# GpSimd sends the rotary rows of the cache pages, SyncE the latent rows, with page numbers read eight at a time

**Profile.** One profiled execution on the slowest core, in us unless ns is written; L12 is line 12 of the kernel. 1 busy time (PEld: TensorE's weight loads), 2 busy tenths in 40 slices (PEclk: granted clock), 3 DMA queues, 4 the chain that ended last, 5 costly groups with the idle time before them and its releaser, 6 DMA issues.

```text
span 2684.2 us, 54325 instructions
## 1 busy us (share of the span) xinstructions
PE 2520.8 (94%) x20379; PEld 2450.0 (91%) x20379; DVE 1647.9 (61%) x2621; ACT 1101.7 (41%) x1515; POOL 254.5 (9%) x339
## 2 busy tenths in 40 slices
PE   5989978999999999997889889978999999999998
PEld 5988978999999999997879668978999999999997
DVE  5889567664566556656863445467664566556654
ACT  4367444443343334434532323344443344334433
POOL 1033130000000000013120000130000000000012
PEclk8999989999999999998997989889999999999999
DMA  6544544555555555554532631444555555555552
GB/s 210 183 131 141 177 137 142 179 180 180 174 178 188 181 181 179 179 181 117 154 101 94 173 94 48 133 133 144 178 179 183 173 177 188 184 180 178 178 184 71
DMA packets 435810, 425.57 MB, mean 159 GB/s; under 512 B 37308, under 2 KB 424468, under 8 KB 435432
## 3 DMA queue, kind: packets, MB, share of 16 engines
q1 hardware_dynamic: 432088, 415.63, 48.8%
q0 software_dynamic: 3200, 6.06, 0.7%
q10 hardware_dynamic: 432, 2.66, 0.3%
HBM read 420.86 MB, written 3.95 MB: 158 GB/s over the span
## 4 chain that ended last, share of the span: by engine, by line
PE 81%; DVE 8%; issue 4%; SPq 3%; POOL 2%; ACT 1%; DMA 0%; DVEq 0%; POOLq 0%; ACTq 0%
PE acc L1577 25%; PE acc L1578 25%; PE acc L1579 25%; DVE f L1266 2%; DVE lo L1044 2%; DVE ssum L1056 1%; SPq L573 1%; SPq L570 1%; SPq L571 1%; PE mis L1901 1%; DVE xnl L1073 1%; ACT hi L720 1%; PE mis L1900 1%; POOL aa L639 0%; POOL aa L637 0%
## 5 line engine op out<-in xcount | busy, mean ns | idle before, releaser
L1044 DVE TENSOR_TENSOR lo<-raw,hi 128x1024 fp32r<-128x1024 f32 x752 | 908.3, 1223 | 811.7 <-ACT hi L720 810.8
L720 ACT ACTIVATE hi<-raw 128x1024 fp32r<-128x1024 f32 x752 | 786.1, 1055 | 908.7 <-PE acc L1579 907.1
L1577 PE MATMUL acc<-xnh,hi 128*128 128x264 f32 x3664 | 1056.4, 288 | 64.6 <-issue 29.8
L1579 PE MATMUL acc<-xnh,lo 128*128 128x264 f32 x3664 | 1052.4, 287 | 0.0
L1578 PE MATMUL acc<-xnl,hi 128*128 128x264 f32 x3664 | 1051.0, 287 | 0.0
L1577 PEld LDWEIGHTS acc<-xnh,hi 128*128 128x128 f32 x3664 | 703.4, 192 | 70.5 <-issue 47.0
L1578 PEld LDWEIGHTS acc<-xnl,hi 128*128 128x128 f32 x3664 | 703.8, 192 | 0.3
L1579 PEld LDWEIGHTS acc<-xnh,lo 128*128 128x128 f32 x3664 | 699.0, 191 | 0.0
L1577 PE MATMUL acc<-hh,hi 128*128 128x264 f32 x2112 | 601.7, 285 | 0.0
L1579 PE MATMUL acc<-hh,lo 128*128 128x264 f32 x2112 | 601.6, 285 | 0.0
L1578 PE MATMUL acc<-hl,hi 128*128 128x264 f32 x2112 | 600.5, 284 | 0.0
(11 more groups left out here) (302 smaller groups left out, 2033.1 us busy)
## 6 DMA issues: line engine op xcount, KB each, us to landing
raw<-in_w_ffn_g SPq DMA_DIRECT2D x192, 512.0 KB, 4.4
raw<-in_w_ffn_u SPq DMA_DIRECT2D x192, 512.0 KB, 3.6
raw<-in_w_ffn_d SPq DMA_DIRECT2D x192, 512.0 KB, 4.2
raw<-in_w_rg_in SPq DMA_DIRECT2D x64, 512.0 KB, 5.0
raw<-in_w_rg_o SPq DMA_DIRECT2D x32, 512.0 KB, 4.2
raw<-in_w_mla_o SPq DMA_DIRECT2D x32, 512.0 KB, 3.4
cpage_h<-in_cache_kv_latent SPq DMA_DIRECT2D x48, 256.0 KB, 2.5
raw<-in_w_dkv SPq DMA_DIRECT2D x8, 512.0 KB, 3.7
```

What stands on the lines that cost most here:

```text
L720: act.activation(hi[:, c % SPLIT, :, 0:n], raw[:, c % RAW, :, 0:n], ACT.Copy).then_inc(s.hi_ready, 1)
L1044: dve.tensor_tensor(lo[:, c % SPLIT, :, 0:n], raw[:, c % RAW, :, 0:n], hi[:, c % SPLIT, :, 0:n].bitcast(F32), ALU.subtract).then_inc(s.lo_ ...
L1577: pe.matmul(out, wh, xh, start=start, stop=False)
L1579: return pe.matmul(out, wl, xh, start=False, stop=stop)
```

**Starting point.**

| | us |
|---|---|
| median of 3 runs | 2687.05 |
| lowest and highest | 2679.49, 2691.43 |
| the profiled execution, its time | 2686.01 |
| its span | 2684.2 |

**Computes.**

```python
DEC_BATCH, PAST_LEN, PAGE_SIZE = 8, 1024, 128
N_HEADS, KV_LORA, ROPE_DIM = 16, 512, 64

def sample_attention(q_lat, q_rope, c_new, kr_new, c_past, kr_past):
    s_past = (jnp.einsum('bqhc,bkc->bhqk', q_lat, c_past).astype(jnp.float32)
              + jnp.einsum('bqhr,bkr->bhqk', q_rope, kr_past).astype(jnp.float32)) * ATTN_SCALE
    s_new = ...
    p = jax.nn.softmax(jnp.concatenate([s_past, s_new], axis=-1), axis=-1)
    return (jnp.einsum('bhqk,bkc->bqhc', p[..., :past], c_past)
            + jnp.einsum('bhqk,bkc->bqhc', p[..., past:], c_new))

# in reference():
    c_past = cache_kv_latent[page_table].reshape(dbsz, -1, KV_LORA)
    kr_past = cache_k_rope[page_table].reshape(dbsz, -1, ROPE_DIM)
```

**Modification.** The rotary rows are issued by GpSimd, after it has sent the middle outputs, and signal semaphores of their own. SyncE issues the latent rows only. Both read the eight page numbers of a batch in one call before they wait for room. TensorE waits for the latent rows before it turns a page, and for the rotary rows of two pages before it turns these.

```diff
+        s.key_in = [[sem(f"key_in{n}_{g}") for g in range(PAGES)] for n in range(3)]
...
+        def page_numbers(engine_type, b):
+
+            return nc.values_load_multi_w_load_instructions(
+                ptab[0:1, PAGES * b:PAGES * b + PAGES], engines=[engine_type], min_val=0, max_val=PHYS - 1)[1]
...
             def pages(b):
 
+                numbers = page_numbers(mybir.EngineType.SP, b)
                 if b >= 3:
                     sp.wait_ge(s.s_out, b - 2)
-                for g in range(PAGES):
-                    page = sp.value_load(ptab[0:1, PAGES * b + g:PAGES * b + g + 1], min_val=0, max_val=PHYS - 1)
+                for g, page in enumerate(numbers):
                     sp.dma_start(page_rows(b, g), ccache[ds(page, 1), :, :].rearrange("a k c -> k (a c)"))\
-                        .then_inc(s.page_in[b % 3][g], 16)
-                    sp.dma_start(kpage[:, b % 3, g, :], kcache[ds(page, 1), :, :].rearrange("a k c -> k (a c)"))\
                         .then_inc(s.page_in[b % 3][g], 16)
...
+            kcache = I["cache_k_rope"]
+            pool.wait_ge(s.ptab_in, 16)
+            pool.wait_ge(s.chunk_used, C_UK)
+            for b in range(NB):
+                numbers = page_numbers(mybir.EngineType.Pool, b)
+                if b >= 3:
+                    pool.wait_ge(s.s_out, b - 2)
+                for g, page in enumerate(numbers):
+                    pool.dma_start(kpage[:, b % 3, g, :], kcache[ds(page, 1), :, :].rearrange("a k c -> k (a c)"))\
+                        .then_inc(s.key_in[b % 3][g], 16)
             squares(2, G_MO)
...
-                    pe.wait_ge(s.page_in[b % 3][g], 32 * (b // 3 + 1))
+                    pe.wait_ge(s.page_in[b % 3][g], 16 * (b // 3 + 1))
...
                 for e in range(2):
                     g = 4 * r + 2 * e
+                    for k in range(2):
+                        pe.wait_ge(s.key_in[b % 3][g + k], 16 * (b // 3 + 1))
                     last = pe.transpose(acc[3][:, P * e:P * e + P],
                                         kpage[:, b % 3, g:g + 2, :].rearrange("p g d -> p (g d)"), ident)
```

More of the change, by code:

```diff
@@ L561, in _ @@
                 chunk(C_UK + u, rows4(I["w_uk"].rearrange("c h d -> c (h d)"), 0, 256 * u))
-            kcache = I["cache_k_rope"]
             ccache = I["cache_kv_latent"]
             def pages(b):
+                numbers = page_numbers(mybir.EngineType.SP, b)
                 if b >= 3:
                     sp.wait_ge(s.s_out, b - 2)
-                for g in range(PAGES):
-                    page = sp.value_load(ptab[0:1, PAGES * b + g:PAGES * b + g + 1], min_val=0, max_val=PHYS - 1)
+                for g, page in enumerate(numbers):
                     sp.dma_start(page_rows(b, g), ccache[ds(page, 1), :, :].rearrange("a k c -> k (a c)"))\
-                        .then_inc(s.page_in[b % 3][g], 16)
-                    sp.dma_start(kpage[:, b % 3, g, :], kcache[ds(page, 1), :, :].rearrange("a k c -> k (a c)"))\
                         .then_inc(s.page_in[b % 3][g], 16)
```

**Estimate beforehand.** SyncE's issue was taken to bound page turning, with TensorE the limit after the change. Seven batches at 12.1 instead of 13.6 us save about 10.5 us, all reaching the end: 2676.5 us, range 2667 to 2686.

**After the run.** Run time went down by 0.52%.

The changed kernel takes 2670.68 us, the median of 20 runs (2667.8 to 2676.94), against 2685.62 us for the kernel before, the median of 20 runs (2677.57 to 2692.69). The ratio is 0.9948, with a 95% interval of 0.9941 to 0.9955: 14 us less (12 to 16).

A forecast was written before the change was run, and what follows sets the result against it.

The forecast's parts named there:

- That the issue of SyncE bound the stage, and that GpSimd beside it wouldn't: Page turning: SyncE's issue sets 13.6 us a batch; after the change perhaps 6, with GpSimd's 6 to 9 beside it.
- The strongest way to a slower kernel: Rotary pages on GpSimd at 2 us each, batches at 16 us, end some 10 us later, 2697 us; slower: 0.07.
- TensorE's own pace, 12.1 us a batch: Page turning after the change: TensorE and its copies become the limit, 11.8 us busy plus 0.3 of waits a batch.
- 0.3 us of waits: Page turning on TensorE: time per batch for waits on copies and softmax, added to 11.8 us busy.
- the forecast 10.5: Page turning, seven batches: 7 x (13.6 - 12.1), about 10.5 us gained.
- That all of it arrives at the end: Everything after page turning hangs on TensorE and moves ahead by as much as the stage gains, about 10.5 us.
- a gain within 0.5%: Whole kernel: time changes by no more than 0.5%, chance 0.62.

**Why the prediction held, and where its sum was off.**

**The main cause.** Of 14 us gained, the source is that SyncE no longer issues the rotary rows: it had sent both kinds of rows of a page, with a number read in between, at 13.6 us for a batch of eight pages, while TensorE can turn and use a batch in 11.29 us. With the rotary rows moved to GpSimd, under semaphores of their own, and each page number still read by itself, the kernel took 2670.06 us (ratio 0.9946, 0.993 to 0.9962), the same as with the full change (2670.68, ratio 0.9948), and the stage of page transposes fell from 98.9 to 81.4 us in both. Reading eight page numbers at a time isn't needed for it; alone, without the move, it brings the stage to 88.1 us and the kernel to 2673.62 us, with SyncE still the limit at 11.6 us a batch. The separate semaphores, by which TensorE waits for the two kinds of rows one after the other, weren't tried alone; the two issues of a page lay 0.52 us apart, so an estimate is that they bring a page forward by about that much once and don't change the pace at which pages come.

**That the issue of SyncE bound the stage, and that GpSimd beside it wouldn't: right.** The prediction was 6 us a batch for SyncE and 6 to 9 for GpSimd, so that TensorE becomes the limit; the trace has 6.8 for SyncE, and for GpSimd 4.62 us of issue plus about 2.5 of reading. In the changed kernel GpSimd waits 6.7 us a batch for room. The strongest way to a slower kernel, 2 us for a rotary page on GpSimd, didn't come: even with single reads a page took 1.13 us. Its price, an end 10 us later than before, was also too high: GpSimd had room for the fourth batch at 1484.92 us, and five batches at 16 us from there end at about 1565 us, where the last rotary rows of the kernel before were issued (1565.80); this is an estimate.

The reading of eight numbers begins with one load that took 0.53 us on SyncE (0.58 on GpSimd); the rest of its 2.6 us, about 0.25 us for each number, goes into registers. A single number cost 0.57 us between two issues (1.09 from issue to issue, less 0.52), of which its load took 0.27 us, so eight at a time save less than half. The Trainium skill, "DMA: Bandwidth & Descriptors", Latency and other measured facts, gives such a load a floor of about 600 ns. The trace doesn't agree: with eight numbers the load is a little below it, and with one number it took 0.27 us on SyncE and 0.29 us on GpSimd.

**TensorE's own pace, 12.1 us a batch: the step that was mis-sized.** The prediction took the share of busy time in a stretch where TensorE waited for pages (12.11 of 14 us), made 11.8 us a batch of it, and added 0.3 us of waits. The changed kernel does a batch in 11.29 us with no wait at all. So the busy time read where TensorE starved contained half a microsecond per batch that the same instructions don't need when their pages are there. A part of it shows in the transposes: four behind a wait counted 0.66 us in the kernel before (first line, from the timeline), while sixteen in a row count 1.90 us up to the next instruction in the changed one (second line, from the chain), 0.48 for four; with the 13 such waits in seven batches that is an estimated 0.3 us a batch, and the rest stays open.

```profile
1483.76 0.66 PE L1808 MATMUL acc<-kc,cpage_h 128*128 128x128 f32 x4 [0.87 <-DMA kpage<-in_cache_k_rope]
```

```profile
1486.76 1.90 PE acc L1821 x16
```

The weight loads don't have this surplus: 8.48 us of 14 before, which is 8.2 for a batch of 13.6 us, and 8.33 in a whole batch after. But they don't give the pace either, as they fill only 8.33 of the 11.29 us of a batch in which TensorE has no gap. The Trainium skill, "Perfetto Trace Analysis", Identifying the Most-Contended Engine, says that matmul busy time is no good measure of TensorE's headroom and points to the weight loads; here the first half agrees (0.5 us off in 11.8), while by the weight loads a quarter of the full batch would have looked free. With 11.29 us the sum of seven batches would have been 7 x (13.6 - 11.29) = 16 us instead of the forecast 10.5; the trace shows 17.5 for the stage.

**That all of it arrives at the end: missed.** The prediction let everything behind the stage move ahead by as much as the stage shrank, and its sum had no term for the end of the program. From the last page to the last output's landing the kernels run alike (1114.6 us before, 1114.7 after), so the gain passes through whole. But all engines drain and meet at the end, and GpSimd's drain grew from 6.80 to 11.21 us with its 64 more DMAs. Before, it ended 0.6 us behind SyncE's; now it ends 5.0 us behind and holds the program. With 64 small DMAs added to GpSimd in the kernel before and nothing else changed, the drain took 10.07 us and the kernel was slower, at a ratio of 1.0021 (1.0008 to 1.0034). So 17.5 - 4.4 = 13.1 us remain of the stage's gain, within the measured 12 to 16. The two misses, 7 us too little for the stage and 4.4 us too much for the end, had opposite signs; that 10.5 us came as near to 14 as it did is in part luck. The prediction also held a gain within 0.5% for twice as likely as a larger one (0.62 against 0.31); the measured 0.52% (0.45 to 0.59) lies on that border.

**What stays open.** In the profiled execution the stage begins 4.2 us earlier than before. That isn't SyncE's relief: with the reading alone changed it begins 71.0 us after GpSimd's last output issue (1397.06 to 1468.1), as in the kernel before (1398.83 to 1469.9), and with only small DMAs added to GpSimd it begins 67.3 us after it (1399.65 to 1466.9), as in the changed kernel (1398.41 to 1465.7); with the rotary rows moved and single reads it is 67.2 us (1398.17 to 1465.4). TensorE's mean granted clock between 1420 and 1440 us was 0.83 with the reading changed and 0.78 in the kernel before, 0.90 with the small DMAs and 0.87 in the changed kernel. Each of these is one profile, and the clocks differ already at 1340 to 1360 us (0.83 and 0.83, 0.66 and 0.68 in the same order), before anything that differs has run. Whether it is chance wasn't tried; the 13.1 us that the stage and the drain leave lie in the measured interval without it.

**What to carry to other kernels.**

Where a queue issues many dynamic DMAs one after another, set its microseconds per tile (number read plus each issue) against the consumer's; two queues, or reading the numbers in one go, pays only until the consumer is the limit, and beyond that the second remedy adds nothing. Read an engine's own pace from a stretch where it doesn't wait, and not from the busy share of a stretch in which it starves; the weight loads alone don't give it. When DMAs move to GpSimd, look at the end of the trace too: its drain grows with them, and counts once it outlasts the last output.

**What the runs showed of the hardware.**

- GpSimd's drain at the end was 6.80 us in the kernel before and with SyncE alone sending, 11.21 us with 64 rotary DMAs more, and 10.07 us with 64 small ones more: divided by 64, 69 and 51 ns for each DMA, though the last of them had been issued over 1,050 us before.
- GpSimd's queue made 32 packets of each rotary DMA (5,248 in all against 3,200), for 128 rows of 256 bytes, and also 32 of a DMA of one row of 256 bytes. Its issue took 0.53 us for the one and 0.49 us for the other.
- The transfers took longer when both queues issued eight in a row, with no harm here, under three batches of room: the rotary rows landed 4.7 us after their issue instead of 2.3 (medians), the latent rows 5.0 and 4.7 instead of 2.5. With both queues and single reads in between it was 3.0 for the rotary rows and 3.2 and 3.3 for the latent ones, so the second queue alone isn't the reason.
- A load of one page number took 0.27 us on SyncE and 0.29 on GpSimd, a load of eight 0.53 and 0.58; each of the eight then took about 0.25 us of register work.
- While TensorE waited for pages in the kernel before, its granted clock fell twice from the full level to means between the two levels, 0.83 and 0.60 (1512 to 1518 us) and 0.66 and 0.77 (1554 to 1560 us). In the 3 us before, TensorE was busy for 1.54 and 1.38 us. In the changed kernel, with TensorE busy for 81.8 of the 83 us from 1470 to 1553, it was 1.00.
